# Fetched rows start one step later, two key products move between output chunks, and ScalarE opens with a square root

## What was changed

Three edits. (1) The six rows ahead of the second attention loop and the three of its step 0 are no longer taken there; rows begin with step 1. 69 instead of 78 rows lie ahead of the last loop, which gets 443 instead of 434. (2) The second half's key products 0 and 1 are made after output chunks 1 and 3 of the first half, into a fixed PSUM bank, and query products 0 and 1 are made ahead of the first retrieval instead of behind it; the loads and the evacuations follow. (3) ScalarE's first instruction is a square root of a constant, and VectorE writes that constant first.

```diff
--- before.py
+++ after.py
@@ -97,8 +97,10 @@
 ROWS = 4 * PICKS
 
 
-ROWS_BEFORE_LOOP, ROWS_PER_STEP, ROWS_PER_MERGE, ROWS_BEFORE_QUERY = 6, 3, 1, 16
-EARLY = ROWS_BEFORE_LOOP + NT * ROWS_PER_STEP + DC * ROWS_PER_MERGE + ROWS_BEFORE_QUERY
+ROWS_PER_STEP, ROWS_PER_MERGE, ROWS_BEFORE_QUERY = 3, 1, 16
+FIRST_ROW_STEP = 1
+LOOP_ROWS = (NT - FIRST_ROW_STEP) * ROWS_PER_STEP
+EARLY = LOOP_ROWS + DC * ROWS_PER_MERGE + ROWS_BEFORE_QUERY
 LATE = ROWS - EARLY
 AHEAD = 9
 
@@ -127,7 +129,7 @@
     order += [(("vm", 0), None), (("v", 0), None)]
     for hf in range(2):
         if hf:
-            order += [(("q", 1, c), None) for c in range(AC)] + [(("v", 1), None)]
+            order += [(("q", 1, c), None) for c in (2, 3)] + [(("v", 1), None)]
 
 
         inputs_of = lambda h, i: [(("bu_re", h, i), (2, 0)), (("bu_im", h, i), (2, 1))]
@@ -156,8 +158,9 @@
             for c in range(DC):
                 order += output_of(1, c + 9) if c + 9 < NT else []
                 order += inputs_of(1, c + 11) if c + 11 < NT else []
-            order += [(("k", 1, 0), None), (("k", 1, 1), None), (("hn2", a), None), (("k", 1, 2), None), (("hn2", b), None),
-                      (("k", 1, 3), None)]
+                order += [(("k", 1, c // 2), (3, 0))] if c in (1, 3) else []
+            order += [(("k", 1, 2), None), (("k", 1, 3), None), (("hn2", a), None), (("q", 1, 0), None), (("hn2", b), None),
+                      (("q", 1, 1), None)]
         else:
             for c in range(DC):
                 order += [((kind, hf, c), None) for kind in ("att", "gg", "val")]
@@ -405,9 +408,12 @@
         branch_from1 = len(loads1)
         loads1 += branches(0, ("att", "gg", "val"))
         wo_from = len(loads1)
-        loads1 += [(("wo", c), w_out[:, c, :], (wo_read, c + 1) if c < DC - 1 else product(("wout", 1))) for c in range(DC)]
-        loads1 += projections("k", w_k, 1)
-        loads2 = projections("qry", w_query, 0) + projections("q", w_q, 1) + values(1)
+        keys1, queries1 = projections("k", w_k, 1), projections("q", w_q, 1)
+        for c in range(DC):
+            loads1 += [(("wo", c), w_out[:, c, :], (wo_read, c + 1) if c < DC - 1 else product(("wout", 1)))]
+            loads1 += [keys1[c // 2]] if c in (1, 3) else []
+        loads1 += keys1[2:] + queries1[:2]
+        loads2 = projections("qry", w_query, 0) + queries1[2:] + values(1)
         loads2 += projections("gate", w_g, 1)
         branch_from2 = len(loads2)
         loads2 += branches(1, ("att", "val"))
@@ -939,16 +945,18 @@
                     c_times_x(1, c + 9)
                 if c + 11 < NT:
                     b_times_u(1, c + 11)
-            inputs("k", 1, 0)
-            inputs("k", 1, 1)
+                if c in (1, 3):
+                    inputs("k", 1, c // 2)
+            inputs("k", 1, 2)
+            inputs("k", 1, 3)
             second_norm(0)
-            inputs("k", 1, 2)
+            inputs("q", 1, 0)
             second_norm(1)
-            inputs("k", 1, 3)
+            inputs("q", 1, 1)
             queries(0)
 
-            for c in range(AC):
-                inputs("q", 1, c)
+            inputs("q", 1, 2)
+            inputs("q", 1, 3)
             value_rows(1)
             mixer(1)
             branches_last()
@@ -1181,6 +1189,8 @@
                         evac_y(1, c)
                         if c == 9:
                             next_b_chunk(2 * NT - 1)
+                        if c in (10, 12):
+                            evac_k(1, (c - 10) // 2)
                 for i in TILES[hf]:
                     ac.wait_ge(h1_ready, i + 1)
                     rms(TT + 1 + i, h_tile[i % 2], P, hn_tile[i % 2])
@@ -1216,6 +1226,7 @@
                 ac.activation(gexp, gexp, ACT.Exp).then_inc(gates_exp, 1)
 
             ac.wait_ge(dve_consts, 1)
+            ac.activation(st[:, 62:63], epsc, ACT.Sqrt)
             for i in range(3):
                 first_rms(i)
             ac.wait_ge(loaded, 16 * SMALL_LOADS)
@@ -1246,11 +1257,12 @@
             evac_v(0)
             mixer(0)
 
-            for c in range(AC):
-                evac_k(1, c)
+            evac_k(1, 2)
+            evac_k(1, 3)
+            evac_q(1, 0)
+            evac_q(1, 1)
             queries(0)
-            for c in range(3):
-                evac_q(1, c)
+            evac_q(1, 2)
             places_to_float(0, PH - 1)
             evac_q(1, 3)
             first_operands(1)
@@ -1339,10 +1351,10 @@
             def mul(out, a, b):
                 return dve.tensor_tensor(out, a, b, ALU.mult)
 
+            dve.memset(epsc, EPS).then_inc(dve_consts, 1)
             dve.memset(bd.rearrange("p a n c -> p (a n c)"), 0.0)
             dve.memset(vm, 0.0)
-            dve.memset(q_head[:], 0.0)
-            dve.memset(epsc, EPS).then_inc(dve_consts, 1)
+            chain(dve.memset(q_head[:], 0.0))
             dve.wait_ge(dve_consts, 1)
 
             def normalise(tile, src, dst, rows):
@@ -1525,14 +1537,14 @@
                                       negate=True).then_inc(rowmax_ready, 1)
                     if hf == 0:
                         recur(0, i)
-                    else:
-                        rows_to(ROWS_BEFORE_LOOP + i * ROWS_PER_STEP + 1)
+                    elif i >= FIRST_ROW_STEP:
+                        rows_to((i - FIRST_ROW_STEP) * ROWS_PER_STEP + 1)
                     drained(dve, name)
                     dve.reciprocal(rinv[:, k:k + 1], rowsum[:, k:k + 1]).then_inc(rinv_ready, 1)
                     if hf == 0 and i % 4 == 1 and i > 4:
                         add_skip(0, i // 4 - 1)
-                    if hf:
-                        rows_to(ROWS_BEFORE_LOOP + (i + 1) * ROWS_PER_STEP)
+                    if hf and i >= FIRST_ROW_STEP:
+                        rows_to((i + 1 - FIRST_ROW_STEP) * ROWS_PER_STEP)
                 if hf == 0:
                     add_skip(0, SC - 1)
                     turn_carry()
@@ -1553,7 +1565,7 @@
                     drained(dve, ("att", hf, c))
                     dve.tensor_tensor(merged[:, c, :], merged[:, c, :], value, ALU.add).then_inc(merged_ready, 1)
                     if hf:
-                        rows_to(ROWS_BEFORE_LOOP + NT * ROWS_PER_STEP + (c + 1) * ROWS_PER_MERGE)
+                        rows_to(LOOP_ROWS + (c + 1) * ROWS_PER_MERGE)
                     else:
                         recur(1, c + 3)
                         if c == 4:
@@ -1607,7 +1619,7 @@
                 score, work, cand, cwork, best, posu = w["score"], w["work"], w["cand"], w["cwork"], w["best"], w["posu"]
                 partu, partf, gexp, norm, which = w["partu"], w["partf"], w["gexp"], w["norm"], w["which"]
                 if hf == 0:
-                    filled(dve, ("k", 1, AC - 1))
+                    filled(dve, ("q", 1, 1))
 
                 def pick_here(h):
                     dve.wait_ge(places_ready, hf * HK + 2 * h + 2)
@@ -1680,7 +1692,6 @@
             dve.wait_ge(table_ready, 1)
             mixer(0)
             find_lists(0)
-            rows_to(ROWS_BEFORE_LOOP)
             mixer(1)
             rows_to(EARLY)
             find_lists(1)
```

## What the kernel has to compute

```python
hn = rmsnorm(h)
q, k, v, f, u, gate = split(hn @ w_in)
att = forgetting_attention(q, k, v, log_sigmoid(f + b_forget))   # 8 heads x 64
y = s5_scan(u, ...)                # 32 groups x 64 complex states
z = gelu(y)
merged = g0 * (att @ w_att) + g1 * (z @ w_glu_val) * sigmoid(z @ w_glu_gate)
h = h + merged @ w_out
hn = rmsnorm(h)
# retrieval: two lists of top 16 of 128 keys, then top 16 of their sums
idx = e1 * 128 + e2
w = softmax(best) * gelu(expert_u[idx] . hn)
h = h + sum(w * expert_v[idx])     # 8 heads x 16 experts per frame
out = rmsnorm(h)[16:]
```

## The kernel as it stood

| what | value |
|---|---|
| median of three runs | 1733.33 us |
| the profiled execution's own time | 1734.27 us |
| its span | 1732.1 us |
| PE busy | 1623.2 us (94%) |
| DVE busy | 1187.1 us (69%) |
| POOL busy | 879.3 us (51%) |
| ACT busy | 343.7 us (20%) |
| chain of waits: DMA, PE, DVE | 39%, 35%, 12% |
| indirect row fetches | 268.47 MB in 512 issues |
| loads issued by SyncE | 219.85 MB |

### One profiled run, no edit

One profiled execution on the slowest core, in us unless ns is written; L12 is line 12 of the kernel. 1 busy time (PEld: TensorE's weight loads), 2 busy tenths in 40 slices (PEclk: granted clock), 3 DMA queues, 4 the chain that ended last, 5 costly groups with the idle time before them and its releaser, 6 DMA issues.

```text
span 1732.1 us, 20488 instructions
## 1 busy us (share of the span) xinstructions
PE 1623.2 (94%) x6590; PEld 1159.6 (67%) x6590; DVE 1187.1 (69%) x2625; ACT 343.7 (20%) x783; POOL 879.3 (51%) x1117
## 2 busy tenths in 40 slices
PE   7989999899599989988799999999999999999998
PEld 5668886687477748877356666666666666666664
DVE  5656499478664467889766667667566666767666
ACT  3244431221244101278100000001000000000001
POOL 5856467358654155800564445455455445544442
PEclk9999999999799989999899999999999999999999
DMA  6422244344898974300799999999999999999997
GB/s 210 122 73 73 69 126 146 110 147 136 306 341 290 338 264 134 122 0 0 282 394 406 409 409 408 409 409 399 408 409 409 409 409 409 409 409 407 409 406 276
DMA packets 139099, 489.47 MB, mean 283 GB/s; under 512 B 16496, under 2 KB 17008, under 8 KB 138880
## 3 DMA queue, kind: packets, MB, share of 16 engines
q0 software_dynamic: 73728, 268.47, 39.8%
q1 hardware_dynamic: 65280, 219.85, 34.8%
HBM read 483.53 MB, written 4.72 MB: 282 GB/s over the span
## 4 chain that ended last, share of the span: by engine, by line
DMA 39%; PE 35%; DVE 12%; POOL 6%; issue 5%; ACT 2%; DVEq 0%; SPq 0%; POOLq 0%; ACTq 0%
DMA ring<-in_expert_v,chosen 24%; PE pair L717 14%; DMA ring<-in_expert_rows,chosen 13%; PE pair L729 5%; PE pair L1005 3%; DVE ring L1464 3%; POOL ring L686 3%; DVE ring L1461 2%; PE pair L1021 2%; DVE temp L1701 2%; PE pair L764 1%; PE pair L996 1%; DMA temp<-in_expert_v 1%; PE pair L750 1%; PE pair L810 1%
## 5 line engine op out<-in xcount | busy, mean ns | idle before, releaser
L686 POOL DMA_INDIRECT ring<-in_expert_rows,chosen x256 | 287.9, 1125 | 359.1 <-DVE ring L1461 315.4
L1005 PE MATMUL pair<-temp,hnT 128*128 128x512 f32 x984 | 448.6, 599 | 13.3 <-DVE hnT L1340 9.2
L1464 DVE SCALAR_TENSOR_TENSOR ring<-ring,chosen 128x1024 f32<-128x1024 f32 x256 | 328.9, 1285 | 161.5 <-DMA ring<-in_expert_v,chosen 157.0
L996 PE MATMUL pair<-hnT,temp 128*128 128x256 f32 x1904 | 430.4, 379 | 0.0
L996 PEld LDWEIGHTS pair<-hnT,temp 128*128 128x128 f32 x1904 | 361.8, 190 | 100.0 <-issue 56.9
L686 POOL DMA_INDIRECT ring<-in_expert_v,chosen x256 | 258.5, 1010 | 267.2 <-DVE ring L1464 245.3
L1461 DVE SCALAR_TENSOR_TENSOR ring<-ring 128x1024 f32<-128x1024 f32 x256 | 309.5, 1223 | 112.7 <-DMA ring<-in_expert_rows,chosen 109.6
L1005 PEld LDWEIGHTS pair<-temp,hnT 128*128 128x128 f32 x984 | 186.1, 192 | 208.8 <-issue 199.2
L1314 ACT ACTIVATE hnT<-pair 128x256 f32<-128x256 f32 x119 | 45.6, 384 | 805.3 <-PE pair L996 692.1
L717 PE MATMUL pair<-hnT,gate_all 128*128 128x256 f32 x624 | 142.2, 385 | 1.4 <-issue 1.4
L717 PEld LDWEIGHTS pair<-hnT,gate_all 128*128 128x128 f32 x624 | 118.6, 193 | 17.3 <-issue 1.7
(11 more groups left out here) (291 smaller groups left out, 1938.5 us busy)
## 6 DMA issues: line engine op xcount, KB each, us to landing
temp<-in_expert_v SPq DMA_DIRECT2D x128, 512.0 KB
temp<-in_expert_u SPq DMA_DIRECT2D x119, 512.0 KB
gate_all<-in_w_query SPq DMA_DIRECT2D x27, 512.0 KB
ring<-in_w_g SPq DMA_DIRECT2D x16, 512.0 KB, 3.5
gate_all<-in_w_g SPq DMA_DIRECT2D x11, 512.0 KB
gate_all<-in_expert_u SPq DMA_DIRECT2D x9, 512.0 KB
ring<-in_w_u SPq DMA_DIRECT2D x8, 512.0 KB, 4.1
ring<-in_w_k SPq DMA_DIRECT2D x8, 512.0 KB, 3.5
```

The lines of the kernel that those rows point to most:

```text
L686: pool.indirect_dma_start(out=gathered[:, g % SLOTS, :], out_offset=None, in_=(expert_rows, expert_v_rows)[part], in_offset=bass.IndirectO ...
L996: mm = pe.matmul(u_out[n % 2], u_in[:, n % 2, c * P:(c + 1) * P], hnT[:, c, FIRST[1]:L], start=(c == 0), stop=(c == DC - 1))
L1005: mm = pe.matmul(pairs[i][:, b * 512:(b + 1) * 512], weighed[n][:, i * P:(i + 1) * P], v_in[:, n % 2, b * 512:(b + 1) * 512], start=False, ...
L1464: dve.scalar_tensor_tensor(out=fin, in0=slot, scalar=wsel[:, at:at + 1], in1=fin, op0=ALU.mult, op1=ALU.add).then_inc(row_done, 1)
```

## A guess before measuring

The prediction took the chain of waits as the bound in front and full DMA (409 GB/s) in the last loop. Its terms, -1 - 3 - 12 + 11 = -5 us, gave 1728 us, range 1717 to 1737.

## Measured

New time over old: 0.9973, so close to no change.

The changed kernel takes 1727.91 us (median of ten runs, 1724.87 to 1732.46) against 1733.14 us (ten runs, 1730.13 to 1738.59) for the kernel before on the same chip. The ratio is 0.9973, 95% interval 0.9963 to 0.9983: 2.9 to 6.4 us faster. The profiled execution took 1727.33 us, with a span of 1725.0 us (1732.1 before).

What follows compares the result with a forecast made beforehand.

Steps and rivals of the forecast that it cites:

- Ahead of the second attention loop, -12 us: Between the indices and the second loop's first row maximum: 14.7 us almost all on the path, 12 us less without the rows.
- The last loop, +11 us for nine more rows: In the last loop, where DMA is full: nine more rows cost 11.6 us if DMA sets the pace; 11 taken.
- The moved key and query products, -3 us: Before the second retrieval: key products no longer ahead of the first normalised tile's transposes; 3 us gained, after some recurrence delay.
- The square root first, -1 us: At the start: the 1.28 us square root table load and the one for Square go; perhaps 1 us survives the next waits.
- The part of the forecast on PSUM pairs: Before the second retrieval: the remaining key products shift to other PSUM pairs, which the output sums don't hold; within the 3 us.
- the delay that the products between the output chunks bring to the recurrence: In the recurrence: some delay from two key products between output chunks, already counted in the 3 us gain; full 7.4 us at worst.

## Looking back

### Why the time was met though its terms were not

The main cause of the measured gain (5.2 us by the medians, 2.9 to 6.4 by the interval) is that fetched rows no longer stand ahead of and in step 0 of the second attention loop; the last loop takes back half of it. With the row schedule alone changed the kernel took 1727.97 us beside 1731.49 for the kernel before in the same runs (ratio 0.9977, 0.9966 to 0.9989); the whole change took 1727.91 beside 1733.14 (0.9973, 0.9963 to 0.9983). In the traces the stretch from the indices to the last loop takes 397.1, 396.1 and 394.3 us in three kernels with the old rows and 379.1, 380.0 and 377.2 in three with the new: 17 us less on the mean. The last loop grew from 899.3 to 899.9 us to 907.9 and 908.2: 8.4 us more. Point by point:

- **Ahead of the second attention loop, -12 us were forecast; it was 17. The place was right, the term too small.** The forecast counted 14.7 us from the indices (the list of rows to fetch) to the first row maximum of the loop and took 12 of them; 14.4 came. It left out what followed: step 0's reciprocal stood behind its first row, and TensorE, idle 14.37 us, came back at a granted clock of 0.50 (1.2 of 2.4 GHz) until about 460 us. From the first maximum to step 2's it took 13.6 us before, 10.4 in the changed kernel and 8.7 with the rows alone changed, where TensorE idled 0.46 us and the clock stayed at 1.00. In the changed kernel TensorE idled 5.49 us and its clock, too, was 0.50 from 440 to 445 us, so how much of its 3.2 us is the clock's and how much the reciprocal's isn't separated. The Trainium skill, "TensorE: Matmul & The Clock Gate", Part 1, says that "the default state is throttled, and activity releases the throttle"; these traces agree, 0.50 behind the two longer waits and 1.00 without one. With only the six rows moved and step 0's three kept, the stretch took 386.4 us, 6 to 9 us more than the 377.2 to 380.0 without them: that is what step 0's own rows are worth of the 17.
- **The last loop, +11 us for nine more rows were forecast; it was 8.4. The mechanism was right, the term too large by what the loop's start gave back.** DMA does set its pace: with half of each `expert_u` load left out the kernel took 1698.98 us and TensorE was busy 200.00 us of 200, where the changed kernel had 194.18. Nine rows are 4.72 MB, 11.5 us at 409 GB/s. But the loop before moved only 30.4 MB in its first 80 us, the changed one 31.6. The 1.26 MB more are 3.1 us at 409 GB/s, and 11.5 - 3.1 = 8.4. The nine rows did not fill that slack themselves: 1.1 MB of it are SyncE's loads of the experts, 0.2 MB rows. In the kernel before, TensorE's first products in the loop, at a granted clock of 0.78 to 0.91 for 60 us, stand in the chain of waits by turns with these loads (5.38, 6.64 and 6.68 us each, where the same product takes 3.46 later); in the changed kernel the clock was 1.00 after 20 us, which fits loads that follow sooner. In all three kernels with 443 or more late rows and full loads the clock was 1.00 after 20 to 40 us and 31.3 to 31.7 MB moved, in the four with fewer after 60 us, with 30.3 to 30.7 MB. Why the clock rises sooner isn't shown, and no run changed it alone. The gain came once: with rows only from step 4 on, nine more lay in the last loop, which grew by another 14.1 us, and the kernel took 1737.28 us.
- **The moved key and query products, -3 us were forecast; it was a loss of 1.3. Here the sign failed.** The part of the forecast on PSUM pairs held: before, the two key products waited 1.64 and 1.18 us for VectorE to free an output sum's pair; with the change the way from the recurrence's last output to the transposes is 13.7 - 10.3 = 3.4 us shorter. The step that failed is the delay that the products between the output chunks bring to the recurrence, which was taken as small: TensorE had gaps of only 0.8 to 0.9 us in every second step there, the two products of 3.45 us fill more than these, and with the products alone moved the recurrence's last output comes 4.6 us later. The net shows at the indices, counted from the forget-gate product (a mark near the start, at 33.5 to 36.4 us): 402.3 to 402.5 us in four kernels with the moved products, 400.9 to 401.2 in four without. The times don't resolve it: with the products alone moved the ratio to the kernel before was 1.0007 (0.9992 to 1.0022).
- **The square root first, -1 us was forecast; no gain is resolved.** Two table loads of 1.28 us left the chain. (The Trainium skill, "ScalarE: Activation LUTs", What ACT_TABLE_LOAD costs, measures about 1283 ns for a load; the trace agrees.) The first state-input products start 0.8 to 2.5 us earlier, but they then wait 2.2 to 2.7 us for weights that land at about 14 us, and take 16.6 to 17.8 us, where the kernels without it took 14.9 to 16.9. The forget-gate product starts between 34.3 and 35.4 us with it and between 33.5 and 36.4 without.

So that the sum of 1728 us was met is luck, as no term had the size forecast and the errors mostly cancelled: 5 us too little gained in front and 2.6 too much charged behind, against 4.3 us for the products and 1 for the start. The traces give 17 - 8.4 - 1.3 = 7.3 us, as the two profiled executions show (7.1 us of span), which is above the interval of the times. These are single executions: the one of the kernel before took 1734.27 us, 1.1 above its median, the one of the changed kernel 1727.33, 0.6 below, and 6.9 - 1.1 - 0.6 = 5.2 us, the difference of the medians. Which stretches differ between executions isn't shown. The measured change is 0.27%, inside the 0.3% to which the forecast gave a chance of 0.36; it held a larger gain likelier (0.51), and the interval reaches into both.

### What to carry to other kernels

Work that waits for a first fetch stood better behind the first step of its loop than ahead of it: that wait held up VectorE, TensorE and ScalarE, while the three steps behind it took nine rows for 3 us at most. Before work is pushed into a loop whose DMA is full, take bytes over measured GB/s as its price. Look at the loop's start by itself: where it runs below that rate, find out what holds it (here TensorE at a low clock), and don't count on the added work to fill it. Work moved into "idle" TensorE time needs gaps longer than itself; add up the gaps in the timeline first.

### What the runs showed of the hardware

- One core moved 408 GB/s on average from 80 us after the start of the last loop to 60 us before the end, some 760 us, in the kernel before and in the changed one. With the `expert_u` loads halved it was 391 GB/s in 200 us of it, and there TensorE had no idle time left.
- Behind an idle time of 5.49 us TensorE's granted clock was 0.50 from 440 to 445 us in the changed kernel; behind 0.46 us, with the rows alone changed, it was 1.00 in the same stretch:

```profile
440.30 0.45 PE L803 MATMUL pair<-ident,gate_all 128*128 128x128 f32 x1 [5.49 <-ACT gate_all L1122]
```

```profile
440.00:445.00 5.00, 4.70 (x17) 0.50 0.88 276
```

- The same state-input products near the start took 14.9 us in the profiled execution before and 17.8 us in the one after, while the profile gives 1.00 for the granted clock in both; what makes them slow there isn't told by these traces.
